# Own tokens' states read at a register offset, the unshifted convolution tap on ScalarE, and a new order of the weight stream, in an eight-core transformer block

## The chip, the cores and the metric

The kernel runs on all 8 cores of one Trainium2 chip, in fp32. The time is the device time of the slowest core in microseconds (us). The runs of the kernel before took 1092.87, 1093.77 and 1096.07 us, median 1093.77.

## What is computed

One layer of a hybrid block over 512 latent tokens of 2048 features, with 256 context tokens. A modulated RMS norm is followed by one input projection whose columns feed three mixers (a two-way gated linear recurrence, pooling, a 2-D Fourier transform) and gates; the mixers' outputs are gated and summed, an output projection follows, then a norm and a SwiGLU. The part that the change touches is the recurrence:

```python
def _rglru_scan(xc, wa, ba, wx, bx, lam, h0, reverse):
    ...
    r = jax.nn.sigmoid(jnp.einsum('blhi,hij->blhj', xh, wa.astype(f32)) + ba.astype(f32)).reshape(B, L, D_LRU)
    i = jax.nn.sigmoid(jnp.einsum('blhi,hij->blhj', xh, wx.astype(f32)) + bx.astype(f32)).reshape(B, L, D_LRU)
    log_a = -RGLRU_C * r * jax.nn.softplus(-lam.astype(f32))
    a = jnp.exp(log_a)
    b = jnp.sqrt(-jnp.expm1(2.0 * log_a)) * (i * xf)
    a_cum, h = lax.associative_scan(_lin_combine, (a, b), axis=1, reverse=reverse)
    return h + a_cum * h0.astype(f32)[:, None, :]
...
    xconv = _centred_depthwise_conv(xa, conv_w, conv_b)
...
    lru_out = ((h_f + h_b).astype(u.dtype) * jax.nn.gelu(ya)) @ w_lru_out
```

The convolution runs over tokens with 4 taps, two to the left, so tap 2 is the unshifted one. The recurrence is computed over the context tokens first and goes on over the latent ones, once forwards and once backwards.

## The kernel before

**Split of the work.** Every core owns 64 of the 512 tokens and computes all of the output for them. It therefore reads nearly all weights, 355.81 MB for a core. The recurrence and the Fourier transform need all tokens, so every core computes their input columns for all 768 tokens ("wide" work: 4 groups of 128 columns for the Fourier branch, then 8 heads of 128 for the recurrence). Of the states of a head it then keeps only its own 64 tokens.

**The stream.** Weights come as entries in one order (`ORDER`, built by `stream_order`, L122, from the string `MIX`, L61). An entry is 1 MiB, or 256 KiB (a quarter of a unit) for wide weights and the pooling weights. There are three kinds. "panel" entries are stationary-token products on TensorE (PE, `panel`, L592); a panel is 1 to 11 entries, 512 columns. "wide" entries (PE, `wide`, L614) are first split by ScalarE (ACT) and VectorE (DVE) in a rounded high part and a rest (`high` L759, `low` L961). "ada_v" entries are multiplied and summed by VectorE (`ada_v`, L967, one instruction at L973). In `MIX` the letters n, w and v give the order of panel, wide and ada_v entries in the middle of the stream, from the end of the first 8 panels to the four panels gate_lru. Behind it come gate_lru (16 entries), lru (8), out (16), the SwiGLU and the down projection, in a fixed order.

**Slots.** `slots` (L153) gives each entry a place in SBUF: 7 slots of 1 MiB, one of which is cut in four small ones for as long as there are short entries; 9 more become free at the end of the wide work (6, in the place of the input), after the ada_v entries (1) and after the recurrent branch (2, from the first use of out0 on). SyncE (SP) issues every transfer of the stream in order (L542 to L564), and waits at L553 to L558 until the earlier entry in the same slot has been used. One entry whose slot is not free holds up all that follow.

**The plan.** `plan` (L255) lays down, for each entry's step, which small tasks each engine does behind it. It walks through the entries with costs in microseconds for every task (`panel_jobs` L185, `wide_jobs` L214) and places a task at the first step at which its predecessors are done by that reckoning, or when something needs it (`needs`, L234). Each of PE, ScalarE and VectorE then executes its own list strictly in order, with semaphores between them. So a task that waits holds up all behind it on its engine.

**A head of the recurrence** (h = 0 to 7, direction d = 0, 1) goes through:
- `wide` on PE: 4 entries into banks 4 and 5, at the end the columns of 768 tokens. The first entry of the next head waits on `conv_done` (L625), since it overwrites the banks.
- `conv` on VectorE (L1052): the unshifted tap at L1064 (with the bias), three shifted taps at L1066, each as 512 + 256 tokens, into xcv_even or xcv_odd (the latter lies in the tile const).
- `gates` on PE (L675, L684 and L685), with gate weights that ScalarE loads for head h+1 after gates(h,1) (`load_gate_weights`, L768), into one buffer; `gates` on ScalarE (L826, L834), which for h > 0 waits on `lru_ready`, that is on own(h-1).
- `decay` (L839) and `roots` (L852, L856 and L857) on ScalarE, in need of other function tables than gates.
- `scan` on VectorE (L1071, L1075 to L1084).
- `own` on VectorE after both directions (L1086): the two directions are added (L1090), multiplied by a mask that is 1 for the core's own block of 64 tokens (L1092), and summed over the eight blocks (L1093); then the product with the gated columns (L1095), which the panels lru read.

The panels that matter at the end: `turn` (L641, L649) transposes an evacuated panel (`evacuate`, L771, L779) so that its features lie on partitions; `use` on VectorE (L985) for the panels four and lru multiplies by the gate and adds to merged (L1005, L1012). The lru panels need own of all heads (L585). norm2 (L1106) stands before the SwiGLU and needs all four out panels.

## Time and profile before

| | |
|---|---|
| median of the runs | 1093.77 us (1092.87 to 1096.07) |
| profiled execution | 1098.44 us |
| its span on the slowest core (3) | 1096.6 us |
| spans of the 8 cores | 1078.0 to 1096.6 us |
| busy on core 3 | PE 880.8 us (80%), VectorE 390.9 (36%), ScalarE 286.1 (26%) |
| moved on core 3 | 355.81 MB, mean 324 GB/s |
| transfers of 1 MiB from the stream | 221 into w_raw, 95 into late_raw |

The profiled execution was 1098.44 us; its span, from the first to the last instruction of core 3, is 1.8 us less. The profile's rows are from that core unless they name another. In rows of instructions, "x2" after a shape means two instructions merged, and the brackets give the idle time of the engine just ahead of the row and what ended it. "issue" is time in which the engine waited for nothing that the profile shows. "DMA share" is the mean busy share of the core's 16 DMA engines in a stretch. The tile names leave out buffer numbers, and const is xcv_odd for odd heads.

### The profile page before, as it was taken

What the parts mean: (1) busy time and instruction counts of PE and PEld (TensorE: products, weight loads), DVE (VectorE), ACT (ScalarE), POOL (GpSimd) and SP (SyncE); (2) the same over time, 40 slices, a digit from 0 to 9 for tenths busy, and PEclk for the clock granted to TensorE, in tenths of its full rate; (3) what the DMA queues carried; (4) which work ended last, traced back from release to release, by engine and by line L of the source; (5) the groups of instructions that cost most, each with busy time, mean ns of one, the idle gap of its engine ahead of it and who ended that gap; (6) DMA issues with size and microseconds to landing.
All of it is one profiled execution on the core that took longest, in us unless ns stands there. A gap on an engine that the chain in (4) does not pass through costs nothing.

```text
span 1096.6 us, 9878 instructions; the slowest of 8 cores (1078.0 to 1096.6 us)
## 1 busy us (share of the span) xinstructions
PE 880.8 (80%) x3896; PEld 436.0 (40%) x3896; DVE 390.9 (36%) x544; ACT 286.1 (26%) x439; POOL 0.2 (0%) x4
## 2 busy tenths in 40 slices
PE   5899659888899989898977188989998776767765
PEld 1343225665665757465623033433332222212222
DVE  1033196656678989699622301110000000000001
ACT  3220081221265375376522610110010000000000
POOL 0000000000000000000000000000000000000000
PEclk9889979988899999899998587878899999999998
DMA  9999999999899999999999979989999999999995
GB/s 281 335 319 312 340 321 321 335 308 339 289 321 331 324 336 342 322 343 325 336 344 346 337 250 334 337 280 341 344 336 337 342 345 329 341 342 328 344 343 197
DMA packets 55631, 355.81 MB, mean 324 GB/s; under 512 B 6177, under 2 KB 6433, under 8 KB 14625
## 3 DMA queue, kind: packets, MB, share of 16 engines
q1 hardware_dynamic: 54434, 353.08, 95.2%
q10 hardware_dynamic: 1152, 2.10, 0.6%
q8 instruction: 32, 0.52, 0.2%
q14 instruction: 13, 0.11, 0.0%
HBM read 354.63 MB, written 0.52 MB: 324 GB/s over the span
## 4 chain that ended last, share of the span: by engine, by line
DMA 42%; PE 40%; DVE 7%; issue 5%; ACT 4%; SPq 2%; DVEq 0%; ACTq 0%
PE bank L611 21%; DMA w_raw<-in_stream 19%; DMA late_raw<-in_stream 18%; DMA w_raw<-in_small 6%; PE bank L635 4%; PE bank L649 3%; PE bank L636 3%; PE bank L638 3%; PE bank L684 1%; DVE w_raw L973 1%; SPq L563 1%; PE bank L716 1%; PE bank L691 1%; PE bank L685 1%; DVE lb L1077 1%
## 5 line engine op out<-in xcount | busy, mean ns | idle before, releaser
L779 ACT ACTIVATE turned<-bank 128x512 f32<-128x512 f32 x65 | 38.6, 596 | 496.9 <-PE bank L611 427.3
L973 DVE SCALAR_TENSOR_TENSOR w_raw<-w_raw,c_row 128x2048 f32<-128x2048 f32 x64 | 146.1, 2288 | 57.6 <-DMA w_raw<-in_stream 57.6
L635 PE MATMUL bank<-u_hi,w_hi 128*128 128x512 f32 x320 | 121.2, 379 | 38.1 <-DVE w_lo L965 27.1
L611 PE MATMUL bank<-late_raw,v_f 128*64 128x512 f32 x376 | 97.3, 659 | 20.7 <-DMA late_raw<-in_stream 11.9
L636 PE MATMUL bank<-u_lo,w_hi 128*128 128x512 f32 x320 | 110.0, 361 | 0.0
L611 PE MATMUL bank<-w_raw,own_u 128*64 128x512 f32 x424 | 101.0, 615 | 7.6 <-DMA w_raw<-in_stream 5.8
L611 PE MATMUL bank<-w_raw,v_f 128*64 128x512 f32 x328 | 84.0, 651 | 13.7 <-DMA w_raw<-in_stream 8.4
L638 PE MATMUL bank<-u_hi,w_lo 128*128 128x512 f32 x320 | 94.0, 359 | 0.0
L635 PEld LDWEIGHTS bank<-u_hi,w_hi 128*128 128x128 f32 x320 | 63.2, 197 | 68.2 <-issue 38.2
L649 PEld LDWEIGHTS bank<-const,turned 128*128 128x128 f32 x520 | 67.4, 202 | 53.5 <-issue 53.1
L611 PE MATMUL bank<-w_raw,c_cols 128*64 128x512 f32 x256 | 66.8, 657 | 26.6 <-DMA w_raw<-in_stream 24.4
L1020 DVE TENSOR_TENSOR hid<-silu_f,bank 128x256 f32<-128x256 f32 x11 | 4.6, 421 | 231.9 <-PE bank L649 231.9
L649 PE MATMUL bank<-const,turned 128*128 128x64 f32 x520 | 75.0, 290 | 2.2 <-issue 2.2
L766 ACT ACTIVATE w_hi<-w_raw 128x512 fp32r<-128x512 f32 x48 | 30.0, 628 | 177.3 <-DMA w_raw<-in_small 160.5
L611 PE MATMUL bank<-late_raw,hid 128*64 128x512 f32 x216 | 52.3, 604 | 27.8 <-DMA late_raw<-in_stream 24.0
L636 PEld LDWEIGHTS bank<-u_lo,w_hi 128*128 128x128 f32 x320 | 63.4, 198 | 8.8 <-issue 0.5
L611 PEld LDWEIGHTS bank<-late_raw,v_f 128*64 128x64 f32 x376 | 27.2, 147 | 79.4 <-issue 52.8
L638 PEld LDWEIGHTS bank<-u_hi,w_lo 128*128 128x128 f32 x320 | 53.9, 198 | 3.2
L611 PEld LDWEIGHTS bank<-w_raw,own_u 128*64 128x64 f32 x424 | 28.3, 139 | 63.2 <-issue 54.3
L611 PEld LDWEIGHTS bank<-w_raw,v_f 128*64 128x64 f32 x328 | 23.7, 146 | 64.3 <-issue 38.7
L982 DVE SCALAR_TENSOR_TENSOR x<-bank,mod,x 128x64 f32<-128x64 f32 x16 | 3.4, 277 | 128.1 <-PE bank L649 128.1
L965 DVE TENSOR_TENSOR w_lo<-w_raw,w_hi 128x512 fp32r<-128x512 f32 x48 | 32.6, 688 | 35.4 <-ACT w_hi L766 35.4
(154 smaller groups left out, 818.1 us busy)
## 6 DMA issues: line engine op xcount, KB each, us to landing
w_raw<-in_stream SPq DMA_DIRECT2D x221, 1024.0 KB, 15.9
late_raw<-in_stream SPq DMA_DIRECT2D x95, 1024.0 KB, 32.1
w_raw<-in_small SPq DMA_DIRECT2D x52, 256.0 KB, 13.0
x_all<-in_x_all SPq DMA_DIRECT2D x4, 1536.0 KB, 23.9
gate_w<-in_gate_weights ACTq DMA_DIRECT2D x8, 256.0 KB, 9.5
x_own<-in_x_own SPq DMA_DIRECT2D x1, 512.0 KB, 20.8
out<-result SPq DMA_DIRECT2D x2, 256.0 KB, 2.1
const<-in_const SPq DMA_DIRECT2D x1, 420.0 KB, 21.3
```

What stands on the lines that cost most here:

```text
L563: sp.dma_start(raw(entry, 0, ENTRY), stream[nbig]).then_inc(landed[slot], 16)
L611: ins = pe.matmul(bank[half, p % 2, :], rows, raw(entry, i * PW, PW), start=k < 2, stop=k >= last_k - 1)
L635: pe.matmul(bank[:, b, 0:z - a], high, u_hi[:, k, a:z], start=k == 0, stop=False)
L636: pe.matmul(bank[:, b, 0:z - a], high, u_lo[:, k, a:z], start=False, stop=False)
L638: ins = pe.matmul(bank[:, b, 0:z - a], low, u_hi[:, k, a:z], start=False, stop=k == KT - 1)
L649: ins = pe.matmul(cols[:, t, :], turned[:, p % 2, t * P:t * P + P], pair, start=True, stop=True)
L684: pe.matmul(bank[:, 6 + g, :], weights, xcv(h)[:, 0:T], start=True, stop=True)
L685: ins = pe.matmul(bank[:, 3, g * TC:g * TC + TC], weights, xcv(h)[:, T:TALL], start=True, stop=True)
L766: act.activation(w_hi[:, u % HI_RING, :], raw(entry, 0, SMALL), ACT.Copy).then_inc(hi_done, 1)
L779: act.activation(turned[:, p % 2, :], bank[:, p % 2, :], ACT.Copy).then_inc(evacuated, 1)
L965: dve.tensor_tensor(lows(entry, 0, SMALL), raw(entry, 0, SMALL), w_hi[:, u % HI_RING, :].bitcast(F32), ALU.subtract).then_inc(lo_done, 1)
L973: dve.scalar_tensor_tensor(src, src, 1.0, c_row[:, :], ALU.mult, ALU.mult, accum_out=mod2[:, a - G1, t:t + 1]).then_inc(ada_v_done, 1)
```

## The change

It does three things. `own` no longer masks and sums: a register holds the first token of the core (64 x core), made once at the start from the same mask, and one instruction adds the two directions' 64 columns at that offset. `conv` keeps its three shifted taps on VectorE; the unshifted one, with the bias, becomes a task `tap` on ScalarE, which takes over the waits on the bank and on the buffer. And the costs of these tasks in the plan and the string `MIX` are new, so the order of stream entries between the first 8 panels and gate_lru is another, and with it the step of nearly every task there.

```diff
-MIX = "vvwnnwnnwnnwvvvnnwwvwwnvnwwvvvvwwvvvwwwvvnwvwwvvvnvvnnwwvvvwvwnnnwvnwvvvnnwvwvnwvnnwnvvnvvnnwwwvwvvnvnnvwvvnnwwvwvvnnnwvwvvnvnwvnvwnnnwvnwvnwvwvnnvnwnvvvnwvwnnvnwnv"
+MIX = "vvwnnnwnnwnnnwvwnwvnwvwvvwvnvwnwvvvwvwwvwvwwvvnnwwvvvwnnvwvvwwnvvwvvnnwvvwnnnnvvwvwvvnwnnnvwnnwwvvvnvnvwvnwvnwvvwvvnnvwnvvnwnvwwvvvnnwvvnnwnwvnwvnnvnwnwvvnnvvwwnnvv"
...
-    jobs = [(("dve", "conv", h), 5.1, [("dve", "scan", h - 2, 1), ("pe", "four_tokens", GROUPS - 1)])]
+    jobs = [(("act", "tap", h), 1.3, [("dve", "scan", h - 2, 1), ("pe", "four_tokens", GROUPS - 1)]),
+            (("dve", "conv", h), 3.8, [("act", "tap", h)])]
...
-    return jobs + [(("dve", "own", h), 2.85, [("dve", "scan", h, 1), ("act", "use", PANEL_AT["ya", h // PT])])]
+    return jobs + [(("dve", "own", h), 0.7, [("dve", "scan", h, 1), ("act", "use", PANEL_AT["ya", h // PT])])]
...
+            def tap(h):
+
+                act.wait_ge(wide_used, WIDE_BEFORE["wide", GROUPS + h, 3] + 1)
+                act.wait_ge(four_ready, GROUPS)
+                if h >= 2:
+
+                    act.wait_ge(scanned, 2 * h - 2)
+                for b, a, n in ((4, 0, T), (5, T, TC)):
+                    ins = act.activation(xcv(h)[:, a:a + n], bank[:, b, 0:n], ACT.Identity,
+                                         bias=prm_of("conv_b", h, 1), scale=prm_of("conv_w", HEADS * CONV_LEFT + h, 1))
+                ins.then_inc(tapped, 1)
...
             def conv(h):
 
-                dve.wait_ge(wide_used, WIDE_BEFORE["wide", GROUPS + h, 3] + 1)
-
-                dve.wait_ge(four_ready, GROUPS)
-                for k in (CONV_LEFT, *(k for k in range(CONV_W) if k != CONV_LEFT)):
-                    tap = prm_of("conv_w", HEADS * k + h, 1)
+                dve.wait_ge(tapped, h + 1)
+                shifted = [k for k in range(CONV_W) if k != CONV_LEFT]
+                for k in shifted:
+                    weight = prm_of("conv_w", HEADS * k + h, 1)
                     shift = k - CONV_LEFT
                     for b, a, n in ((4, 0, T), (5, T, TC)):
                         first, end = max(0, -shift), n - max(0, shift)
                         src, dst = bank[:, b, first + shift:end + shift], xcv(h)[:, a + first:a + end]
-                        if shift == 0:
-                            ins = dve.tensor_scalar(dst, src, tap, prm_of("conv_b", h, 1), ALU.mult, ALU.add)
-                        else:
-                            ins = dve.scalar_tensor_tensor(dst, src, tap, dst, ALU.mult, ALU.add)
-                    if k < CONV_W - 1:
+                        ins = dve.scalar_tensor_tensor(dst, src, weight, dst, ALU.mult, ALU.add)
+                    if k != shifted[-1]:
                         link(ins)
                 ins.then_inc(conv_done, 1)
...
             def own(h):
 
                 dve.wait_ge(scanned, 2 * h + 2)
-                states = lb[:, 0, 0:T]
-                link(dve.tensor_tensor(states, states, lb[:, 1, 0:T], ALU.add))
-                blocks = states.rearrange("p (b n) -> p b n", n=OWN)
-                link(dve.tensor_tensor(blocks, blocks, spread(mask, OWN), ALU.mult))
-                link(dve.tensor_reduce(lt[:, 0:OWN], states.rearrange("p (b n) -> p n b", n=OWN), AX.X, ALU.add))
+                mine = bass.ds(first_token, OWN)
+                link(dve.tensor_tensor(own_sum[:, :], lb[:, 0, mine], lb[:, 1, mine], ALU.add))
                 dve.wait_ge(columns_used, PANEL_AT["ya", h // PT] + 1)
-                dve.tensor_tensor(lru_own[:, h, :], lt[:, 0:OWN], lru_own[:, h, :], ALU.mult).then_inc(lru_ready, 1)
+                dve.tensor_tensor(lru_own[:, h, :], own_sum[:, :], lru_own[:, h, :], ALU.mult).then_inc(lru_ready, 1)
...
+            for core in range(NCORES):
+                ins = dve.memset(ramp[:, core:core + 1], float(OWN * core))
+            link(ins)
+            dve.wait_ge(const_landed, 32)
+            link(dve.tensor_tensor(ramp[:, :], ramp[:, :], mask, ALU.mult))
+            link(dve.tensor_reduce(first_own[:, :], ramp[:, :], AX.X, ALU.add))
+            link(dve.tensor_copy(first_own_int[:, :], first_own[:, :]))
+            first_token = dve.value_load(first_own_int[0:1, 0:1], min_val=0, max_val=T - OWN)
+
             dve.tensor_scalar(c2[:, :], poly, 1e-20, -RGLRU_C / 2, ALU.max, ALU.mult).then_inc(c2_ready, 1)
```

The end of the middle part under both strings, read off `plan`. The unit is how many MiB of the stream are in when the entry is.

| | before | after |
|---|---|---|
| last wide entry of head 6 | step 174, unit 139 | step 175, unit 140 |
| last wide entry of head 7 | step 193, unit 155 | step 191, unit 153 |
| PE: gates(6,0), gates(6,1) | steps 186, 197 | steps 182, 190 |
| PE: gates(7,0), gates(7,1) | steps 205, 211 | steps 197, 205 |
| VectorE: conv(7) | step 205 | step 195 |
| VectorE: scan(6,1), own(6) | step 212 | steps 198, 199 |
| VectorE: use of panel four3 | step 212, ahead of scan(6,1) | step 212, ahead of scan(7,0) |
| VectorE: scan(7,0), scan(7,1), own(7) | step 212 | step 212 |
| ScalarE: gates(6,0), gates(6,1) | steps 197, 205 | steps 190, 194 |
| ScalarE: gates(7,0), gates(7,1) | step 212 | steps 205, 209 |
| lru0.0, the first piece of the first lru panel | step 212, unit 174 | step 212, unit 174 |
| out1.2, next in the slot of lru0.0 | step 226, unit 188 | step 226, unit 188 |

In both, unit 161 ends gate_lru0 (step 199) and unit 169 ends gate_lru2 (step 207), and PE turns four3 in step 206 before and in step 207 after.

## Rows read from the trace of the kernel before

**Rows 1.** Span and mean granted TensorE clock of cores 3 and 7.
```profile
core 3: 1096.6 us, clock 0.914
...
core 7: 1094.1 us, clock 0.938
```

**Rows 2.** The page: the chain that ended last, by engine.
```profile
DMA 42%; PE 40%; DVE 7%; issue 5%; ACT 4%; SPq 2%; DVEq 0%; ACTq 0%
```

**Rows 3.** Stretches of core 3: stretch and length, busy us (instructions), clock, DMA share, GB/s.
```profile
140.00:285.00 145.00, 115.59 (x529) 80.74 (x530) 100.61 (x130) 44.08 (x73) 0.00 (x0) 0.88 0.96 325
285.00:300.00 15.00, 15.00 (x69) 9.98 (x70) 8.14 (x9) 4.95 (x8) 0.00 (x0) 0.92 0.68 258
300.00:560.00 260.00, 238.14 (x1146) 151.83 (x1144) 208.38 (x257) 141.82 (x205) 0.00 (x0) 0.97 0.99 331
560.00:625.00 65.00, 32.47 (x128) 13.10 (x124) 13.32 (x17) 29.82 (x41) 0.00 (x0) 0.79 1.00 343
625.00:645.00 20.00, 11.13 (x50) 4.76 (x52) 6.99 (x9) 4.04 (x13) 0.00 (x0) 0.73 0.68 235
...
715.00:725.00 10.00, 7.93 (x27) 2.87 (x28) 3.69 (x9) 0.32 (x1) 0.00 (x0) 0.63 0.54 208
725.00:1085.00 360.00, 285.24 (x1252) 98.30 (x1250) 8.49 (x26) 23.17 (x42) 0.00 (x0) 0.95 0.99 337
...
631.00:632.00 1.00, 0.00 (x0) 0.00 (x0) 0.97 (x1) 0.00 (x0) 0.00 (x0) 0.50 0.26 107
```

**Rows 4.** The issuing queue's waits, 596 to 650 us: total, times, longest.
```profile
SPq L563 <- PE bank L611: 45.2, 7, 30.9
```

**Rows 5.** Instructions at the end of the recurrence: start, length, engine, line, tiles.
```profile
578.04 0.83 ACT L857 ACTIVATE lt<-lt 128x768 f32<-128x768 f32 x1
...
587.77 0.42 DVE L1005 SCALAR_TENSOR_TENSOR t_gate<-t_gate,bank 128x256 f32<-128x256 f32 x1 [32.20 <-PE bank L649]
...
618.78 1.03 ACT L848 ACTIVATE lt<-la,c 128x768 f32<-128x768 f32 x1 [3.63 <-DVE lb L1084]
...
629.51 0.69 DVE L1090 TENSOR_TENSOR lb<-lb 128x512 f32<-128x512 f32 x1
...
632.01 0.22 DVE L1095 TENSOR_TENSOR lru_own<-lt,lru_own 128x64 f32<-128x64 f32 x1
...
632.38 1.98 PE L611 MATMUL bank<-w_raw,lru_own 128*64 128x512 f32 x4 [26.30 <-DVE lru_own L1095]
```

**Rows 6.** Stretches of cores 7, 5 and 4, in this order.
```profile
625.00:645.00 20.00, 9.11 (x34) 3.53 (x36) 7.38 (x9) 5.96 (x13) 0.00 (x0) 0.62 0.59 213
...
710.00:740.00 30.00, 27.93 (x107) 10.48 (x108) 4.10 (x10) 3.18 (x5) 0.00 (x0) 0.74 0.88 286
...
710.00:740.00 30.00, 30.00 (x124) 11.29 (x122) 0.42 (x1) 3.84 (x6) 0.00 (x0) 0.81 0.99 354
```

**Rows 7.** PE's gates(7,0), and the gate weights' issues (median us to landing).
```profile
579.66 2.05 PE L684 MATMUL bank<-const,gate_w 128*128 128x512 f32 x2 [6.21 <-issue]
...
gate_w<-in_gate_weights ACTq DMA_DIRECT2D x8, 256.0 KB, 9.5
```

**Rows 8.** A VectorE tap, a ScalarE table load and gate pair; line 924's Identity.
```profile
546.02 1.26 DVE L1064 TENSOR_SCALAR const<-bank,prm 128x512 f32<-128x512 f32 x2
...
569.08 1.28 ACT L834 ACT_TABLE_LOAD   x1
...
571.31 1.05 ACT L834 ACTIVATE lb<-bank,prm 128x512 f32<-128x512 f32 x2
...
L924 ACT ACTIVATE x_all<-x_all,shift,scale x16: 584/693/813, 139.5 to 162.1; 128x512 f32<-128x512 f32 x8, 128x256 f32<-128x256 f32 x8
```

**Rows 9.** The constants' issue, and the end of VectorE's idle time at the start.
```profile
const<-in_const SPq DMA_DIRECT2D x1, 420.0 KB, 21.3
...
47.86 0.17 DVE L995 TENSOR_TENSOR shift<-bank,prm 128x8 f32<-128x8 f32 x1 [37.98 <-PE bank L649]
```

**Rows 10.** PE at the start of head 1's weights.
```profile
282.86 0.77 PE L635 MATMUL bank<-u_hi,w_hi 128*128 128x512 f32 x1 [4.11 <-issue]
```

More of the change, by code:

```diff
@@ L21 @@
 F32R = mybir.dt.float32r
+I32 = mybir.dt.int32
 ALU = mybir.AluOpType
@@ L467, in build @@
         quarter = new("quarter", [1])
+        ramp = new("ramp", [NCORES])
+        first_own = new("first_own", [1])
+        first_own_int = new("first_own_int", [1], I32)
+        own_sum = new("own_sum", [OWN])
         spare = new("spare", [1])
@@ L510, in build @@
         pooled_ready = sem("pooled_ready")
-        conv_done, gate_ready, gate_out = sem("conv_done"), sem("gate_ready"), sem("gate_out")
+        tapped, conv_done, gate_ready, gate_out = sem("tapped"), sem("conv_done"), sem("gate_ready"), sem("gate_out")
         decayed, rooted, scanned = sem("decayed"), sem("rooted"), sem("scanned")
@@ L871, in task @@
                     act.activation(four_own[:, g, :], bank[:, 3, 0:OWN], ACT.Copy).then_inc(four_out, 1)
+                elif what == "tap":
+                    tap(*arg)
                 elif what == "gates":
```

## The prediction, made before the change was run

> **What bounds the kernel now.** The time is that of the slowest core, so I read the spans first: core 3, with core 7 close behind [rows 1]. The chain that ended last is 42% transfers and 40% matmuls; VectorE has 7% of it and ScalarE 4% [rows 2]. So the engines that the change relieves matter only where they hold up the stream of weights. Where that is, the DMA share by stretch shows [rows 3]. From 725 to 1085 us it is 0.99: the stream runs unbroken, and whatever it lost earlier is simply the delay with which it ends. Earlier, core 3 loses (1 - share) x length: 5.8 us between 140 and 285, 4.8 between 285 and 300, 2.6 between 300 and 560, 6.4 between 625 and 645, 4.6 between 715 and 725.
>
> The hole at 625 has a single cause. The issuing queue waits there for PE, 30.9 us in one piece [rows 4]: out1.2 goes into the slot of lru0.0, the first piece of the recurrent branch's output panel. lru0.0 is the 174th unit of 1 MiB in the order, and 13 more have slots of their own; so 187 units are in when the queue runs dry at 631 [rows 3]. PE starts lru0.0 at 632.4, after 26.3 us idle, when own(7) has written the last head [rows 5]. Core 7 has the same hole, 8.2 us [rows 6]. The hole at 715 is a consequence: PE works off what piled up, reaches the second norm with all slots full, and while it waits there nothing is freed.
>
> Why is own(7) so late? Roots(6,1) ended at 578.9, but VectorE reached their scan only after 588: it had stood idle for 32.2 us before the use of panel four3, which is ahead of that scan in its queue [rows 5] and needs a turn that PE makes behind gates(7,0). And these waited 6.2 us for gate weights, which land 9.5 us after their issue [rows 7].
>
> **The change, part by part.**
> *Own.* From the add's start at 629.51 to the product's end it takes 2.7 us [rows 5]. Sum, mask and reduction over 512 columns go; an add of 64 columns comes. The product of 64 columns takes 0.22 us [rows 5], so the new step is two such, about 0.5. No row shows an operand at a register offset: it costs at least nothing and, as a bound, what is removed (2.2 us). I take nothing, as the nearest row is the same product at a fixed address. Saved: 2.2 us a head, 18 us of VectorE. On the chain it counts twice at the end, for own(6) and own(7): 4.4 us.
>
> *The unshifted tap.* VectorE's two instructions go, 1.26 us; ScalarE reads the same two shapes out of PSUM, with a bias and a scale, in 1.05 [rows 8]. That is 10 us less on VectorE in all. The shifted taps stay and start a semaphore later, behind 1.05 us in place of 1.26: nothing on the path if ScalarE is free. The wait is new: behind it on VectorE stand splits and modulation products, behind the tap on ScalarE evacuations and gates. ScalarE was busy 142 of 260 us between 300 and 560, VectorE 208 [rows 3]. That cover is why I cost the wait at nothing; without it, it is the slower case below. Identity had no table load in the input stage [rows 8].
> The Trainium skill ("ScalarE: Activation LUTs", Rules for kernel authors) speaks against the move: multiplications and additions belong on VectorE. By its cost formula ("What ACT_TABLE_LOAD costs") the pair is estimated at 0.71 + 0.49 - 0.09 = 1.11 us, close to the row, and the sum would change by under 0.5 us over eight heads.
>
> *Setup.* The register is made ahead of c2: eight memsets, a product, a reduction, a conversion, a load, and a wait for the constants, which land 21.3 us after an issue in the first 5 us. VectorE then idles 38.0 us, until 47.86 [rows 9]; that hides all of it. If the cover were gone, a dozen small instructions at about 0.2 us: 2.5.
>
> *The stream order.* Same entries, bytes and queue; only places change, and with them every due time of the plan. Read off the code for both strings: the last piece of head 7's weights ends unit 153 in place of 155, and out1.2 still waits for lru0.0 with 187 units in. On PE, gates(7,0) come in step 197 in place of 205, gates(7,1) in 205 in place of 211. On VectorE, scan(6,1) and own(6) come in steps 198 and 199 in place of 212, no longer behind the use of four3; the convolution of head 7 in 195 in place of 205. That is the main term. By hand: at 343 GB/s [rows 3] a unit takes 3.06 us, so with 187 units at 631, unit 153 lands at 527. Gates(6,0) take 3.4 us (a table load of 1.28, then two such pairs, [rows 8]). From a decay to the end of its scan it is 10.7 us (618.78 to 629.51 [rows 5]), twice, and own 0.5: 552, with some 4 us behind modulation products 556. Gates(7,0) need their weights, issued after gates(6,1) near 543 and landed near 553, PE's matmuls, and on ScalarE come behind the evacuation of gate_lru0: they end near 565, roots(7,0) near 571. Scan(7,0) still stands behind the use of four3, whose turn follows unit 169, in at 576: with PE's work and the use it starts near 581 and ends near 586. Another 10.7 and 0.5: own(7) near 598 in place of 632. The hole is there only while own(7) ends after about 626, so a fifth of this move closes it, and a stray wait of 10 or 20 us would not reopen it. At 598 PE is three units behind the stream, at 632 it was fourteen; so the slots are free when it comes to the norm, and the hole at 715 goes too. I let all of both go.
>
> *The middle.* What the other holes do is not to be had from the rows. Of the 13.2 us I bound the gain at half, since 28 us leave VectorE, and a loss at the whole again: PE is busy 369 of 420 us there [rows 3], which leaves any order little slack. I take a gain of 1.
>
> **The sum.** Core 3: 1096.6 - 11.0 = 1085.6. Core 7: 1094.1 - 8.2 = 1085.9. A neighbour gives a little back: while core 5 moved 286 GB/s, core 4 moved 354 [rows 6], where unbroken stretches show 337 to 343 [rows 3]; that is 1 us in 30. The Trainium skill ("HBM Reference") says that the two cores of a domain share its bandwidth, and by that rule the trace agrees. So 1086.9, less 1 for the middle: 10.7 below the span. The profiled execution took 1098.4, 4.7 above the median of the runs; the holes belong to the kernel, so I take the 10.7 off the median, 1093.8: **1083**.
>
> **The rivals.**
> *The middle closes too*, since VectorE is the busier helper: half of 13.2 us more, 1077. Against it: the largest hole there, at 285, goes with PE's wait of 4.1 us for the first convolution [rows 10], a path that is not shortened. Chance 0.16.
> *The chain moves only by its shorter steps.* A wait at the end, for the single buffer of gate weights, takes the place of the old one: own(7) comes 4.4 us earlier, the first hole falls to 2, the second stays: 1089. Against it: that load is issued after gates(6,1), which move up too. 0.10.
> *A new hole in the middle cancels the gain*: 1091 to 1096. There are four small slots, and every order has places where they run out. 0.13.
> *Slower: the tap comes late.* It stands behind the split of the same step on ScalarE, and for heads 2, 3 and 5 right behind gates(h-1,1), 2.1 to 3.4 us. PE can't start the next weights before the convolution has read the bank. In the trace one such wait of 4.1 us goes with a hole of 4.8 [rows 3, 10]. If four more heads do the same, 19 us come on top: 1102. It decides once the wait exceeds those 4 us while all four small slots are out. For it: PE's load. Against it: before, the convolution waited behind the same step's split on VectorE. 0.11.
> *The change doesn't do what it says*: with slow addressing own takes its 2.7 us again. That costs 4.4 us of a move of 34, so it alters no number.
>
> **How the numbers follow.** Forecast 0.50, the others as given. A measurement of this kernel tells 0.3% (3.3 us) from no change. Faster: 0.50 + 0.16 + most of the 0.10, 0.74. Same: 0.13 and the rest, 0.15. Slower: 0.11. The range of 1072 to 1095 holds the better middle and most of the cancelling case; about 0.15 lies above it and 0.04 below.
>
> **What would show it.** Right: own(7) near 600, and in any case before 625; no single queue wait of 30 us; a DMA share near 1 from 560 to 1085; own at 0.5 us; the tap pair at 1.05 with no table load of its own. Wrong: the hole at 631 still there with an early own(7) (then slots made it, not the chain); PE idle ahead of each head's second set of weights (the late tap); new stretches below 0.9 between 140 and 560.

## The result, and the profile of the changed kernel

The kernel before took 1098.68 us (median, 20 runs) beside the changed one, which took 1092.05 us (20 runs). The ratio is 0.9932, 95% interval [0.9906, 0.9958]: 7.4 us less, between 4.6 and 10.3. Two later comparisons of the same two kernels gave 0.9919 [0.9894, 0.9944] and 0.9915 [0.9883, 0.9947], 9 us less. The forecast, 1083.0 against 1093.8, is a ratio of 0.990: the right sign, and a gain of 10.7 us forecast where 7.4 to 9.4 came. The kernel before itself lay at 1098.7, 1103.6, 1089.9 and 1103.7 us in four comparisons, so ratios are compared below, not times. A ratio leaves out the slow executions, most of which had one half of the chip at a lower clock; the medians include them.

Spans of cores in the profiled execution of the changed kernel (core 0 is now the slowest):

```profile
core 0: 1091.3 us, clock 0.933
...
core 3: 1086.3 us, clock 0.936
...
core 7: 1078.9 us, clock 0.961
```

The page: busy time, and the chain that ended last (before: [rows 2]).

```profile
PE 870.2 (80%) x3896; PEld 435.8 (40%) x3896; DVE 364.0 (33%) x523; ACT 294.5 (27%) x455; POOL 0.2 (0%) x4
...
DMA 48%; PE 41%; DVE 6%; issue 3%; ACT 2%; SPq 1%; DVEq 0%; ACTq 0%
```

VectorE is busy for 364.0 us in place of 390.9: 27 us less, against 28 worked out. The same stretches of core 3 as in [rows 3] (busy us of PE, PEld, VectorE, ScalarE and GpSimd, clock, DMA share, GB/s), then 15 us that the old order had no hole in:

```profile
285.00:300.00 15.00, 15.00 (x72) 11.65 (x71) 9.69 (x12) 10.78 (x14) 0.00 (x0) 0.81 0.73 249
...
560.00:625.00 65.00, 42.57 (x186) 15.79 (x188) 10.72 (x14) 24.87 (x47) 0.00 (x0) 0.89 0.99 339
625.00:645.00 20.00, 15.74 (x84) 7.54 (x82) 3.39 (x8) 2.12 (x5) 0.00 (x0) 1.00 1.00 344
...
715.00:725.00 10.00, 7.07 (x34) 2.51 (x32) 0.42 (x1) 0.60 (x1) 0.00 (x0) 1.00 1.00 338
...
230.00:245.00 15.00, 15.00 (x67) 12.89 (x66) 9.76 (x11) 3.04 (x5) 0.00 (x0) 0.81 0.78 248
```

From 625 to 645 the DMA share was 0.68 and is 1.00; from 715 to 725 it was 0.54 and is 1.00. Both holes at the end are gone. But the share is 0.78 between 230 and 245. What the queue and PE waited for, 560 to 700 us, core 3 (total, times, longest):

```profile
SPq L569 <- PE bank L617: 76.8, 40, 4.4
...
PE bank L617 <- DVE lru_own L1108: 11.9, 1, 11.9
```

The issuing queue's longest wait is 4.4 us, not 30.9 [rows 4]; PE waits for own(7) 11.9 us, not 26.3 [rows 5]. VectorE and ScalarE at the end of the recurrence, in the form of [rows 5]:

```profile
556.52 0.22 DVE L1106 TENSOR_TENSOR own_sum<-lb 128x64 f32 x1
556.78 0.23 DVE L1108 TENSOR_TENSOR lru_own<-own_sum,lru_own 128x64 f32<-128x64 f32 x1
581.52 0.42 DVE L1025 SCALAR_TENSOR_TENSOR t_gate<-t_gate,bank 128x256 f32<-128x256 f32 x1 [24.52 <-PE bank L655]
...
582.32 0.95 DVE L1091 SCALAR_TENSOR_TENSOR lb<-lb,const 128x768 f32<-128x768 f32 x1
...
600.42 0.96 DVE L1091 SCALAR_TENSOR_TENSOR lb<-lb,const 128x768 f32<-128x768 f32 x1 [13.24 <-ACT lt L875]
...
605.32 0.23 DVE L1106 TENSOR_TENSOR own_sum<-lb 128x64 f32 x1
605.58 0.22 DVE L1108 TENSOR_TENSOR lru_own<-own_sum,lru_own 128x64 f32<-128x64 f32 x1
...
594.10 0.60 ACT L785 ACTIVATE turned<-bank 128x512 f32<-128x512 f32 x1 [10.04 <-PE bank L655]
```

own is L1106 and L1108, 0.23 and 0.22 us: the register offset costs nothing that shows, and the step takes 0.5 us, as forecast. own(6) ends at 557.0 (forecast 556), the use of four3 starts at 581.5 (581), scan(7,0) ends at 587.2 (586). own(7) ends at 605.8, 8 us later than the 598 forecast, because ScalarE's decay(7,1) stands behind the evacuation of gate_lru2 (L785), which waited 10.0 us for PE's turn of gate_lru0. By core its last product starts between 594.9 and 608.7, mean 602.4, in place of 627.1.

**How holes are compared below.** (1 - DMA share) x length, summed over windows of 5 us and averaged over the 8 cores of a profile: idle us of the DMA engines. A share above 1 counts as 1, so a stretch of 30 us without a hole still shows 0.1 to 0.4. The last two columns place own(7) in the stream: how many units of 1 MiB the core had moved (inputs, some 9, included) when own(7)'s last product began, and how long that was after the 174th. They are read off the same windows, and within a profile the cores agree in the first to about 0.5 of a unit (in the widest case, 1.2).

| kernel | 220 to 245 | 285 to 310 | 345 to 380 | 620 to 650 | 710 to 740 | all to 1050 | units in at own(7) | us after the 174th |
|---|---|---|---|---|---|---|---|---|
| before | 0.9 | 3.6 | 2.2 | 6.4 | 1.5 | 29.7 | 196.3 | 69.2 |
| after | 3.9 | 2.9 | 1.1 | 0.2 | 0.3 | 20.9 | 187.9 | 43.2 |
| order_only | 3.3 | 2.1 | 1.1 | 0.3 | 0.2 | 22.9 | 188.5 | 44.6 |
| code_only | 0.2 | 3.4 | 1.0 | 6.0 | 0.2 | 23.6 | 196.2 | 68.5 |
| four3_later | 0.5 | 3.0 | 2.3 | 6.2 | 1.1 | 25.7 | 196.3 | 69.3 |
| before_two_gate_buffers | 0.4 | 3.1 | 3.1 | 2.8 | 0.2 | 23.4 | 195.4 | 65.8 |
| chain_first | 0.2 | 3.0 | 1.9 | 1.2 | 0.9 | 20.2 | 194.8 | 64.3 |
| chain_one_gate_buffer | 0.3 | 3.9 | 2.5 | 0.2 | 0.2 | 23.0 | 193.9 | 61.0 |
| chain_first_own_tap | 0.3 | 2.5 | 1.3 | 1.1 | 0.2 | 19.1 | 194.9 | 64.3 |
| after_once_more | 3.6 | 0.3 | 0.4 | 0.2 | 0.2 | 18.5 | 188.0 | 43.5 |
| after_again | 2.9 | 0.5 | 1.1 | 0.2 | 0.2 | 19.1 | 188.1 | 43.6 |
| after_two_later | 4.4 | 0.2 | 0.6 | 0.2 | 0.2 | 19.0 | 188.2 | 43.5 |
| after_two_gate_buffers | 3.0 | 0.3 | 1.0 | 0.3 | 0.3 | 20.2 | 187.9 | 42.8 |
| order_and_own | 3.7 | 1.5 | 0.6 | 0.3 | 0.2 | 20.1 | 187.8 | 42.2 |

### The profile page after: what moved, and what is told of

Same layout as the page of the kernel before. It is cut to its first block, busy times and chain, and to the rows that moved or that the text cites. A ratio compares the mean times of both kernels' runs of the same rounds, so it can differ in the third digit from the quotient of the medians.

```text
span 1091.3 us, 9878 instructions; the slowest of 8 cores (1078.9 to 1091.3 us)
## 1 busy us (share of the span) xinstructions
PE 870.2 (80%) x3896; PEld 435.8 (40%) x3896; DVE 364.0 (33%) x523; ACT 294.5 (27%) x455; POOL 0.2 (0%) x4
## 4 chain that ended last, share of the span: by engine, by line
DMA 48%; PE 41%; DVE 6%; issue 3%; ACT 2%; SPq 1%; DVEq 0%; ACTq 0%
DMA late_raw<-in_stream 27%; DMA w_raw<-in_stream 18%; PE bank L617 16%; PE bank L641 5%; PE bank L642 5%; PE bank L644 5%; PE bank L655 3%; DMA w_raw<-in_small 2%; DVE w_raw L993 2%; PE bank L690 2%; PE bank L691 1%; PE bank L722 1%; PE bank L665 1%; PE bank L677 1%; PE bank L697 1%
## 5 line engine op out<-in xcount | busy, mean ns | idle before, releaser
L785 ACT ACTIVATE turned<-bank 128x512 f32<-128x512 f32 x65 | 38.7, 596 | 490.6 <-PE bank L617 443.8
L993 DVE SCALAR_TENSOR_TENSOR w_raw<-w_raw,c_row 128x2048 f32<-128x2048 f32 x64 | 146.0, 2288 | 70.4 <-DMA w_raw<-in_stream 70.4
L641 PE MATMUL bank<-u_hi,w_hi 128*128 128x512 f32 x320 | 125.0, 391 | 36.6 <-DVE w_lo L985 16.4
L642 PE MATMUL bank<-u_lo,w_hi 128*128 128x512 f32 x320 | 113.9, 372 | 0.0
L617 PE MATMUL bank<-w_raw,own_u 128*64 128x512 f32 x424 | 105.6, 632 | 5.0 <-DMA w_raw<-in_stream 4.2
L617 PE MATMUL bank<-w_raw,v_f 128*64 128x512 f32 x320 | 79.4, 620 | 27.1 <-DMA w_raw<-in_stream 21.3
L644 PE MATMUL bank<-u_hi,w_lo 128*128 128x512 f32 x320 | 97.8, 372 | 0.0
L641 PEld LDWEIGHTS bank<-u_hi,w_hi 128*128 128x128 f32 x320 | 66.9, 209 | 71.8 <-issue 52.9
L642 PEld LDWEIGHTS bank<-u_lo,w_hi 128*128 128x128 f32 x320 | 66.8, 209 | 8.6
L644 PEld LDWEIGHTS bank<-u_hi,w_lo 128*128 128x128 f32 x320 | 56.7, 208 | 3.0
L617 PEld LDWEIGHTS bank<-w_raw,v_f 128*64 128x64 f32 x320 | 20.9, 139 | 72.9 <-DMA w_raw<-in_stream 36.0
L617 PE MATMUL bank<-w_raw,hid 128*64 128x512 f32 x144 | 34.9, 605 | 16.6 <-DMA w_raw<-in_stream 15.5
```

Source lines behind the costliest of these rows:

```text
L617: ins = pe.matmul(bank[half, p % 2, :], rows, raw(entry, i * PW, PW), start=k < 2, stop=k >= last_k - 1)
L641: pe.matmul(bank[:, b, 0:z - a], high, u_hi[:, k, a:z], start=k == 0, stop=False)
L642: pe.matmul(bank[:, b, 0:z - a], high, u_lo[:, k, a:z], start=False, stop=False)
L644: ins = pe.matmul(bank[:, b, 0:z - a], low, u_hi[:, k, a:z], start=False, stop=k == KT - 1)
L785: act.activation(turned[:, p % 2, :], bank[:, p % 2, :], ACT.Copy).then_inc(evacuated, 1)
L993: dve.scalar_tensor_tensor(src, src, 1.0, c_row[:, :], ALU.mult, ALU.mult, accum_out=mod2[:, a - G1, t:t + 1]).then_inc(ada_v_done, 1)
```

## Experiments: the order or the code?

The kernel before lay at 1103.63 us beside the first four kernels.

**order_only**: the changed kernel with the old `own` and the old `conv` put back. The string, the costs and so every step of the plan stay. The edit is shown against the changed kernel.

```diff
...
-                link(dve.tensor_tensor(own_sum[:, :], lb[:, 0, mine], lb[:, 1, mine], ALU.add))
+                link(dve.tensor_tensor(states, states, lb[:, 1, 0:T], ALU.add))
+                link(dve.tensor_tensor(blocks, blocks, spread(mask, OWN), ALU.mult))
+                link(dve.tensor_reduce(lt[:, 0:OWN], states.rearrange("p (b n) -> p n b", n=OWN), AX.X, ALU.add))
...
-                dve.wait_ge(tapped, h + 1)
+                dve.wait_ge(wide_used, WIDE_BEFORE["wide", GROUPS + h, 3] + 1)
+                dve.wait_ge(four_ready, GROUPS)
```

> The order and plan of the changed kernel with the old instructions: own masks and sums, conv does all four taps on VectorE. Theory: the order carries the gain at the end; own(7) ends near 615 us (609 in the changed kernel plus slower own and conv), before the 626 at which the hole at 631 goes, so that hole is shut and the ratio to the kernel before is 0.992 to 0.996. Rival (the shorter instructions carry it): the hole stays at 4 us or more, ratio 0.998 to 1.002. The new hole at 220 to 245 us is there (3 us or more) if it comes from the order.

Ratio 0.9913 [0.9882, 0.9944]. Core 3:

```profile
220.00:245.00 25.00, 25.00 (x113) 21.53 (x111) 15.75 (x18) 6.00 (x11) 0.00 (x0) 0.81 0.83 292
...
625.00:645.00 20.00, 16.06 (x86) 7.28 (x82) 2.54 (x6) 2.61 (x7) 0.00 (x0) 1.00 0.99 335
```

The whole gain is there without the new code, and so is the new hole at 220 to 245. own(7)'s last product starts at 608.0 us in the mean of the cores, earlier than the 615 expected.

**code_only**: the new `own` and `tap` in the order and the steps of the kernel before, each tap at the start of its convolution's step on ScalarE.

```diff
+for _, _, _act, _dve in STEPS:
+    for _t in [t for t in _dve if t[0] == "conv"]:
+        _act.insert(0, ("tap", _t[1]))
```

> The new instructions (own at a register offset, tap on ScalarE) in the order and plan of the kernel before, each tap at the start of the step of its conv. Theory: own(7) comes 4 to 6 us earlier, near 627; the hole at 631 shrinks from 6.4 to 1 to 3 us and the one at 715 may stay on some cores: ratio 0.995 to 0.998. Rival (the instructions carry the gain): 0.993 or less. No hole above 1.5 us at 220 to 245.

Ratio 0.9972 [0.9946, 0.9997]: 3 us at most likely, hardly told from nothing. own(7) comes with 196.2 units in (before: 196.3), at 628.4 us in the mean (627.1). The hole stands:

```profile
625.00:645.00 20.00, 14.15 (x62) 5.74 (x64) 4.04 (x6) 3.86 (x15) 0.00 (x0) 0.80 0.70 247
715.00:725.00 10.00, 10.00 (x52) 3.93 (x52) 0.42 (x1) 0.98 (x2) 0.00 (x0) 1.00 0.99 341
```

The shorter own freed 2.2 us twice on VectorE, and own(7) moved by 0.7 us against the stream. Its chain runs through ScalarE's queue, where gates(7,0) stand behind the evacuation of gate_lru2, which waits for PE's turn of gate_lru0, and that turn has its place in the stream. Work saved ahead of such a wait is absorbed by it. The trace of the kernel before has this wait too, on ScalarE of core 3:

```profile
587.84 0.60 ACT L779 ACTIVATE turned<-bank 128x512 f32<-128x512 f32 x1 [8.97 <-PE bank L649]
597.60 0.60 ACT L779 ACTIVATE turned<-bank 128x512 f32<-128x512 f32 x1 [9.17 <-PE bank L649]
598.22 1.28 ACT L834 ACT_TABLE_LOAD   x1
```

Its own(6) ended at 596.2 us, so it was not what gates(7,0) (L834) waited for; the prediction did not read these rows. The hole at 715, which I had called a consequence of the one at 631, isn't there although that one is.

## Experiments: which wait holds own(7)?

**four3_later**: the kernel before, with the use of panel four3 moved behind own(6) in VectorE's queue, which removes the stray wait of [rows 5].

```diff
+        late = [t for t in dve if t == ("use", PANEL_AT["four", 3])]
+        if late and ("own", 6) in dve:
+            dve.remove(late[0])
+            dve.insert(dve.index(("own", 6)) + 1, late[0])
```

> The kernel before, with one thing changed: on VectorE the use of panel four3 stands behind own(6) in place of ahead of scan(6,1). Theory (that stray wait makes own(7) late, and own(7) makes the hole): scan(6,1) starts near 579, own(7) ends near 623 in place of 632, the hole at 631 falls under 1 us on most cores, ratio 0.993 to 0.996. Rival (the gate weights or gates(7,1) on PE hold the chain anyway): own(7) moves by less than 3 us, ratio 0.999 to 1.001.

Ratio 0.9997 [0.9972, 1.0022]. On core 3 scan(6,1) started at 579.5 and own(6) 9 us earlier, as meant; own(7) stayed, with 196.3 units in. ScalarE, start, length, line, idle time ahead:

```profile
578.67 0.83 ACT L871 ACTIVATE lt<-lt 128x768 f32<-128x768 f32 x1
588.27 0.60 ACT L793 ACTIVATE turned<-bank 128x512 f32<-128x512 f32 x1 [8.77 <-PE bank L663]
598.04 0.60 ACT L793 ACTIVATE turned<-bank 128x512 f32<-128x512 f32 x1 [9.17 <-PE bank L663]
598.65 1.28 ACT L848 ACT_TABLE_LOAD   x1
```

gates(7,0) (L848) stand at 598.65 behind the evacuation of gate_lru2 (L793), which waited 9.17 us for PE, as in the kernel before. The stray wait was real and cost nothing: own(6) comes 9 us earlier and then waits at that evacuation. As far as it blamed the place of four3's use, my account of why own(7) was late fell here.

**before_two_gate_buffers**: the kernel before, gate weights in two buffers with a semaphore each, loaded a head earlier.

```diff
-        gate_w = new("gate_w", [4, P])
+        gate_w = new("gate_w", [2, 4, P])
...
-                if d == 1 and h + 1 < HEADS:
-                    load_gate_weights(h + 1)
+                if d == 1 and h + 2 < HEADS:
+                    load_gate_weights(h + 2)
```

> The kernel before with two buffers of gate weights, each loaded a head earlier. Theory: gates(7,0) on PE no longer wait 6.2 us, four3's turn comes that much earlier, own(7) ends near 626 and the hole at 631 shrinks to under 2 us: ratio 0.994 to 0.997. Rival (the 9.5 us load is hidden or replaced by another wait): own(7) moves by less than 2 us, ratio 0.999 to 1.001.

Ratio 0.9967 [0.9946, 0.9989]. own(7) comes 3.4 us earlier against the stream (65.8 in place of 69.2 us after the 174th unit), and the hole shrinks by as much, from 6.4 to 2.8 us. So the wait of 6.2 us ahead of gates(7,0) [rows 7] did hold PE, and through it the chain. The profile of before doesn't name what ended it; that of code_only does:

```profile
578.53 2.04 PE L694 MATMUL bank<-const,gate_w 128*128 128x512 f32 x2 [7.05 <-DMA gate_w<-in_gate_weights]
```

The 3.4 us are less than the wait, and the hole is 2.8 us, not under 2; the ratio lies within the expected 0.994 to 0.997.

**chain_first**, and with it three more kernels, the kernel before at 1103.72 us. The old order of the stream, old own, old taps, two gate buffers; only tasks of the last two heads move in the queues.

```diff
+    for place, task in enumerate([("scan", 6, 1), ("own", 6), ("use", PANEL_AT["four", 3])]):
+        move(3, task, 212, place)
+    move(2, ("gates", 7, 0), 208, at(208, 2, ("roots", 6, 1)) + 1)
+    move(1, ("gates", 7, 1), 210, 0)
+    move(2, ("gates", 7, 1), 211, 0)
+    move(2, ("decay", 7, 0), 212, 0)
+    move(2, ("roots", 7, 0), 212, 1)
```

> The kernel before with its own order of the stream, its mask and its four taps. Only the last two heads' tasks move within the three queues: scan(6,1) and own(6) ahead of the use of four3 on VectorE; gates(7,0) right behind roots(6,1), and roots(7,0) ahead of the evacuation of gate_lru2 on ScalarE; gates(7,1) a step earlier on PE; and the gate weights have two buffers. Theory (what the new order brings is an own(7) before 626 and nothing else of weight): own(7) falls from about 629 to 600 to 615 on every core, the mean idle time of the DMA engines between 620 and 650 from 6 us to under 1, that between 220 and 245 stays below 1, and the time is 6 to 9 us below the kernel before, a ratio of 0.992 to 0.9945: as much as the whole change, without its order. Rival (the moved chain is not enough: the slot of lru0.0 or another comes free late for another reason, or the new order gains elsewhere too): own(7) is early, but the ratio stays at 0.996 to 1.000. Second rival: another wait takes the place of these, as it did when four3's use alone was moved, and own(7) stays after 622.

Ratio 0.9949 [0.9929, 0.9970]. The hole falls to 1.2 us, yet own(7) starts at 621 to 634 us. In time of day it hardly moved; against the stream it moved by 4.9 us (64.3 in place of 69.2). So "before 626" was the right threshold for core 3 alone: what counts is the distance to the units that landed. Of the expectation the hole holds roughly (1.2 us, not under 1); the 600 to 615 us don't, nor does as much gain as the whole change. By time of day it is the second rival that came, an own(7) that stays near or after 622. The chain was shortened less than meant. PE, core 3:

```profile
577.87 1.94 PE L633 MATMUL bank<-w_raw,own_u 128*64 128x512 f32 x8
588.59 3.68 PE L633 MATMUL bank<-w_raw,own_u 128*64 128x512 f32 x8 [8.78 <-ACT turned L801]
592.06 3.20 PE L633 MATMUL bank<-late_raw,own_u 128*64 128x512 f32 x8
```

PE waited 8.78 us for the evacuation of gate_lru1, which I had put behind gates(7,0), and these behind own(6). Eight matmuls that take 1.94 us at 577.87 then take 3.68 at 588.59, at a granted clock of 0.50, the level of 1.2 GHz:

```profile
588.00:592.00 4.00, 3.41 (x8) 1.01 (x10) 0.00 (x0) 0.54 (x2) 0.00 (x0) 0.50 0.96 348
...
595.00:600.00 5.00, 5.00 (x20) 2.06 (x18) 0.00 (x0) 0.15 (x1) 0.00 (x0) 1.00 1.01 329
```

**chain_one_gate_buffer**: the same moves, one buffer.

> The moves of tasks alone, with the one buffer of gate weights. Theory: gates(7,0) and gates(7,1) wait up to 6 us for their weights as before, so own(7) comes some 4 to 8 us later than with two buffers, at 605 to 622, still before 626: idle time between 620 and 650 under 1.5 us, ratio 0.992 to 0.996. Rival (the wait for gate weights decides, as two buffers alone closed half the hole): own(7) after 622 on some cores and idle time of 2 to 5 us there, ratio 0.996 or more.

Ratio 0.9945 [0.9916, 0.9975]. own(7) lies 61.0 us after the 174th unit, and the tail is whole:

```profile
625.00:645.00 20.00, 17.76 (x91) 7.74 (x88) 0.00 (x0) 4.25 (x15) 0.00 (x0) 0.97 1.00 339
715.00:725.00 10.00, 10.00 (x54) 4.49 (x54) 0.42 (x1) 0.98 (x2) 0.00 (x0) 1.00 1.00 348
```

I had expected it 4 to 8 us later than with two buffers; it came 3.3 us earlier: a wait of 6.6 us ahead of gates(7,0) took the place of the 8.8 us for the evacuation as PE's idle time; the evacuation held it for 0.2 us here. With the same theory's other number it agrees: no hole, and 0.9945 (6 us), the size of the hole's mean of 6.4. Four kernels now line up: 69.2 us after the 174th unit gives a hole of 6.4, 65.8 gives 2.8, 64.3 gives 1.2, 61.0 gives 0.2, which is none. Each us of own(7) is one us of hole, and about 6 us close it.

**chain_first_own_tap**: chain_first with the new own and tap.

> The same moves and two buffers, with the own tokens read at the register offset and the unshifted tap made by ScalarE at the start of the convolution's step. Theory: now that the chain of the last two heads is not tied to a later turn of PE, the shorter own counts once more for each of them, so own(7) comes 2 to 5 us before that of the kernel without it; but the hole is already gone, so the time agrees within 0.2%. Rival (a late tap costs slots in this order): 0.3% slower or more, with idle time of the DMA engines at 285 to 310 above the 3.4 us that the same code had with the order of before.

Ratio 0.9969 [0.9935, 1.0002], own(7) 64.3 us after the 174th unit, hole 1.1. The shorter own moved nothing here either; the theory's 2 to 5 us fell. The times can't be told apart (intervals overlap), and idle time at 285 to 310 is 2.5 us, so the late tap has no sign for it.

**after_once_more**: the changed kernel, unchanged, in the same comparison.

> The changed kernel again, beside the three others on the same chip. All theories: 0.990 to 0.994 of the kernel before, with 2 to 4 us of idle time between 220 and 245 and none at 620 to 650. If the early chain in the old order is as good or better than this, the new order is worth only its early chain; if this is clearly better, the order gains elsewhere too.

Ratio 0.9915 [0.9883, 0.9947]. That is 3 us less than the old order with an early chain (0.9945 and 0.9949), with intervals that overlap: by the middle values the early chain carries two thirds of the gain and something else in the order the rest, but the intervals don't tell that rest from nothing.

## Experiments: what the new order costs and what the rest is worth

The kernel before lay at 1089.90 us beside these four. **after_again** is the changed kernel, as it is.

> The changed kernel once more, beside the other three: the same ratio as before within the intervals, 0.991 to 0.996; holes of 3 to 4 us at 220 to 245 us on every core, and own(7) at 600 to 610.

0.9919 [0.9894, 0.9944], idle time 19.1 us in all, 2.9 of it at 220 to 245 and 0.5 at 285 to 310.

**after_two_later**: the last wide entry of the fourth Fourier group (3.3) and the first of head 0 (4.0) stand two ada_v units later in the stream, and their tasks go with them.

```diff
+    at = list(range(len(STEPS)))
+    at[first:first + 2 * n] = at[first + n:first + 2 * n] + at[first:first + n]
...
+move_later(74, 2)
```

> The changed kernel with the wide entries 3.3 and 4.0 (and their tasks) two ada_v units later in the stream, all else in place. Theory: the hole at 220 to 245 comes from the four small slots: with wide3.0 at unit 60.25 and wide4.0 at 63.25 the stream can run only 3 units (9 us) ahead of PE there. Two units more (6 us) shut that hole: 3.9 us on the mean of the cores falls under 1, ratio 0.002 to 0.003 lower than the changed kernel beside it. Rival (PE is simply behind there, whatever the slots): the hole moves a few us later and keeps its size, same ratio within 0.001.

0.9951 [0.9930, 0.9973]: slower than the changed kernel, and the hole at 220 to 245 grew to 4.4 us. It isn't a matter of two units. Nor is it simply that PE is behind: on core 3 of the changed kernel PE is busy for all 25.0 us there, but in after_once_more core 6 has a hole of 4.8 us with PE busy for 20.95, and PE waited 6.2 us between 205 and 245 for what VectorE writes (w_lo, the rests of the wide weights):

```profile
220.00:245.00 25.00, 20.95 (x95) 17.51 (x95) 15.93 (x19) 6.64 (x12) 0.00 (x0) 0.86 0.81 280
...
PE bank L641 <- DVE w_lo L985: 6.2, 2, 4.1
```

What sets this hole stays open. That the kernel is slower although its idle time is 19.0 us in all is not explained either.

**after_two_gate_buffers**: as above, in the changed kernel.

> The changed kernel with two buffers of gate weights. Theory: with the chain already ahead of the stream at its end, the load's 9.5 us costs PE idle time but no hole there; ratio to the changed kernel beside it within 0.001, own(7) 3 to 8 us earlier without effect on the time. Rival (PE waits for gate weights make the holes at 285 to 380): these shrink by half and the ratio falls by 0.002.

0.9932 [0.9908, 0.9956], as the changed kernel or a little above; own(7) comes 1.1 us earlier, not 3 to 8. Where own(7) is early already, the same buffers that brought 3.6 us before bring nothing.

**order_and_own**: the changed kernel with the unshifted tap back on VectorE.

> The changed kernel with the unshifted tap back on VectorE (order and own of the change). Theory: the tap's place is worth nothing now, as neither conv nor own is on the path that makes a hole: within 0.001 of the changed kernel beside it. Rival A (the tap on ScalarE delays the convolution and costs): 0.001 to 0.003 lower, holes at 285 to 380 smaller. Rival B (the relief of VectorE is worth something): 0.001 to 0.003 higher.

0.9917 [0.9894, 0.9940] against 0.9919: the tap is worth nothing that shows in the time, either way. The idle time at 285 to 310 is 1.5 us, though, against 0.5 with the tap on ScalarE; in order_only, also with four taps on VectorE, the six cores at nearly full clock have 0.6 to 2.3. That is the opposite of rival A, and too little for these intervals.

**Holes that need a lower clock.** In the profile of before, the hole at 715 stood on cores 2, 3 and 5 (2.0, 4.8 and 3.8 us), whose mean granted clock from 710 to 740 was 0.74, and on no core at 0.97 or more (0.1 to 0.4 us); core 4, at 0.81, had 0.4, and a dip of its DMA share to 0.84 just before, at 705. The 0.74 is made of 0.81 and of some 6 us at 0.50 (714 to 720 on core 3), which began as PE stood idle ahead of the hole. In chain_first the hole stood on cores 2 and 3, in four3_later on 4 and 5, again at 0.74 to 0.80; in code_only all cores were at 0.98 or more, and none had it.

The order of the stream counts as well. From 650 to 760 us, eight cores of the profiles in the old order were held at 0.81, and their idle time is 1.5 to 5.3 us; twelve cores of the profiles in the new order were, and theirs is 0.5 to 1.2, no more than on cores at full clock (0.4 to 1.6). Core 3 of before, then core 6 of after_again, then core 0 of after_again at a higher clock:

```profile
650.00:760.00 110.00, 100.63 (x412) 42.25 (x411) 12.63 (x38) 12.90 (x25) 0.00 (x0) 0.77 0.96 321
...
650.00:760.00 110.00, 102.52 (x418) 39.52 (x416) 8.79 (x27) 11.24 (x20) 0.00 (x0) 0.79 1.00 341
...
650.00:760.00 110.00, 85.84 (x404) 32.78 (x402) 7.52 (x22) 11.42 (x20) 0.00 (x0) 0.97 1.00 341
```

At full clock PE is busy for 101.4 of these 110 us in the old order (code_only, core 3) and for 85.8 here. By these profiles the hole at 715 needs both a core at a lower clock and the old order, and the new order takes it away. No run sets the clock, so this is read from which cores have the hole. It is one candidate for what the new order gains beyond its early chain: chain_first still has 0.9 us there.

At 285 to 310 us the new order has a hole that follows the clock. First core 3, then core 7 of the changed kernel's first profile:

```profile
285.00:310.00 25.00, 25.00 (x110) 17.62 (x109) 19.51 (x24) 17.78 (x24) 0.00 (x0) 0.81 0.83 271
...
285.00:310.00 25.00, 20.00 (x91) 13.53 (x87) 20.62 (x25) 20.34 (x28) 0.00 (x0) 0.93 1.01 338
```

Core 3 had a granted clock of 0.81, flat, since 165 us; a wide matmul (L641) took 432 ns in the median there and 392 on core 7. PE had been busy 159.5 of 160 us on core 3 from 160 to 320, and 146.0 on core 7. All six cores at 0.81 have the hole (2.8 to 4.5 us), the two others don't (0.4 and 0.2). In after_again no core had that clock in this stretch, and the mean fell from 2.9 to 0.5 us. In the old order the hole there is 2.5 to 3.9 us at nearly full clock. Most of these stretches at 0.81 lasted about 155 us, with dips to 0.50 in them; they came on pairs of cores and began between 20 and 690 us.

## Why the prediction was right or wrong

**What bounds, and the cause of the hole at 631: right.** It is own(7) ahead of lru0.0, and it closes after a fifth of the move (34 us were forecast; about 6 are needed, by the four kernels above). The new order is the main term: order_only has the whole gain.

**The dates of the new chain: right up to own(6) and scan(7,0)** (within 1.5 us on core 3), then 8 us late at own(7) for one evacuation that I had left out of ScalarE's queue. It cost nothing: 8 us late is still some 20 us early.

**The step that failed is the sum**, where it reads "the holes belong to the kernel, so I take the 10.7 off the median". I took the slowest core's holes of one profile, 11.0 us, as the kernel's. The mean over the 8 cores of that profile is 6.4 at 631 and 1.5 at 715, together 7.9, of which 7.4 went. The mis-sized term is the 4.6 us at 715. Behind it stands a mechanism that was wrong, "The hole at 715 is a consequence": code_only has 6.0 us at 631 and nothing at 715, and core 2 of chain_first has 1.4 at 631 and 4.3 at 715. The hole comes with a stretch at a lower clock in the old order, and over the 56 cores of the seven profiles in the old order its mean is 0.6 us, where 0.2 is none. The new order did take it away, as forecast, but there was less to take.

With 7.4 in place of 11.0, less 1 for the neighbour, plus 1 for the middle, the sum gives 7.4, the value of the first comparison; the two others gave 9. That is worked out after the fact and from one pair of profiles: that a hole counts with its mean over the cores is argued, not shown. A second part of the distance is no mechanism: the 1083 went down from 1093.8, the median of three runs, and twenty runs gave 1098.7.

**Own on the chain, 4.4 us: wrong in size.** Measured together with the tap, 0 to 0.7 us in the old order (code_only 68.5 against 69.2 us after the 174th unit; none in chain_first_own_tap) and 1.4 in the new (after 43.2, order_only 44.6). It was not part of the sum, which went by holes, but it was the whole of the rival in which the chain moves only by its shorter steps, and that rival's 1089 rested on it.

**The stray wait for four3: a cause that was none.** With it gone, gates(7,0) still stood behind the evacuation of gate_lru2. The wait for gate weights, which the prediction named as the last cause, was the one whose removal showed.

**The middle, a gain of 1: near by luck.** It is the small rest of larger terms. In the mean of the cores 220 to 245 lost 3.0 us, 285 to 310 gained 0.7 in the first profile and about 3 where the clock was whole (0.5 and 0.3 us left), 345 to 380 gained 1.1. Over 140 to 560 us idle time was 11.9 us before, and 12.1, 9.5 and 9.3 in the three profiles of the changed kernel: nothing gained in one, 2.5 in two. The rival of a new hole in the middle was half right: the hole came, and did not cancel the gain.

**The neighbour, 1 us: not shown.** Idle time fell by 8.8 us in the pair of profiles, the mean span of the 8 cores only from 1088.4 to 1084.8. Bytes moved per busy us fell from 342 to 336 GB/s between 245 and 380, mean of the cores, but code_only and four3_later have 336 there too, with the hole at 631 still in place; over 100 to 1050 us it is 340.9 and 340.4, which is 1.4 us. The Trainium skill ("HBM Reference") says that two cores share a domain's bandwidth; this pair of profiles shows no clear sign of it. What the missing 5 us are stays open.

**The tap: no cost and no gain, as forecast.** The pair took 1.21 us at 504.04 on core 3, not 1.05, with no table load of its own; the late-tap rival, 1102 us, shows nowhere (order_and_own). The row taken for it was a pair with a fixed scale (0.5 in gates); the tap reads both its scale and its bias from prm. By the cost formula of the Trainium skill ("ScalarE: Activation LUTs", What ACT_TABLE_LOAD costs) each such operand adds 0.09 us, so the prediction's 1.11 counts one too few, and the estimate is about 1.3 (0.80 + 0.59 - 0.09); the measured 1.21 lies between. The Trainium skill ("ScalarE: Activation LUTs", Rules for kernel authors) would rather have it on VectorE, where the pair took 1.26 us [rows 8]; here neither engine bounds, and the placement changed nothing in the time. **The setup** is hidden:

```profile
25.80 0.17 DVE L1210 TENSOR_TENSOR ramp<-ramp,const 128x8 f32<-128x8 f32 x1 [16.60 <-DMA counts<-in_const]
...
26.19 0.15 DVE L1212 CAST first_own_int<-first_own 128x1 int32<-128x1 f32 x1
27.31 0.17 DVE L1215 TENSOR_SCALAR c<-lam 128x16 f32<-128x16 f32 x1 [0.96 <-DVE first_own_int L1212]
47.28 0.17 DVE L1015 TENSOR_TENSOR shift<-bank,prm 128x8 f32<-128x8 f32 x1 [19.79 <-PE bank L655]
```

## What to carry to other kernels

A hole that one profile shows on its slowest core may be that execution's, not the kernel's: look at all cores, and at more than one profile, and check whether the cores that have it are those with a lowered clock. In this case the mean over the cores forecast the gain better than the slowest core did. Place a late task by the units landed when it ends, not by time; in the profile of before, cores that differ by 15 us in time agree to half a unit in that. And where a chain threads several in-order queues, the longest wait that the profile shows may be only one of several that set the same end; before crediting a shortened step, look for the next wait on something tied to the stream.

## What the hardware showed that I had not expected

A 64-column VectorE operand at a register offset costs what a fixed one costs: 0.23 against 0.22 us. The granted clock stood at 0.81 for about 155 us on pairs of cores, at other places in each execution, with matmuls 10% longer (432 against 392 ns). DMA holes of mostly 3 to 5 us went with it at 285 us in the new order of the stream and at 715 in the old one, and none did between 650 and 760 us in the new one. And after a wait of 8.8 us eight matmuls of PE took 3.68 us, not 1.94, at 1.2 GHz.
